# Running the passes of a down projection back and forth, and combining its accumulators on VectorE

### What is the reference?

```python
D_MODEL, SEQ, D_FF = 2048, 512, 8192
h2 = rms_norm(x, norm_mlp_pre[l])
a = jax.nn.relu(h2 @ w_up[l])
x = x + rms_norm((a * a) @ w_down[l], norm_mlp_post[l])
```

### What does the change do?

The order of the four passes is reversed in every second round. Two passes that follow each other across a round's end then have the same column and group; they accumulate in the same PSUM banks over twelve sets, and the products are read out once. This makes 56 products read out in place of 70: 14 copies, and 42 additions in place of 56. The eight combining operations of a column move from GpSimd to VectorE, one after each set in three of the last passes and five behind the last. Further, two activation loads are issued three sets later, the loads of the plain weights signal other semaphores, and the helper `is_early` is constant.

```diff
+PASSES = [(r,) + p for r in range(N_ROUND) for p in ((0, True), (0, False), (1, True), (1, False))[::-1 if r % 2 else 1]]
...
         def is_first(s):
-            return s // PER % 2 == 0
+            return PASSES[s // PER][2]
...
+        def opens(s):
+            p = s // PER
+            return p == 0 or PASSES[p - 1][1:] != PASSES[p][1:]
+        def closes(s):
+            p = s // PER
+            return s % PER == PER - 1 and (p + 1 == len(PASSES) or PASSES[p + 1][1:] != PASSES[p][1:])
+        def is_early(s):
+            return False
...
     (SyncE, loads)
                     for kk in (4, 5):
                         sp.dma_start(AF[kk][:], a_dram[kk][:, 0:4]).then_inc(ax_landed[kk], 16)
+                if n == PER + 3:
+                    for kk in (4, 5):
                         sp.dma_start(AS[kk][:], a_dram[kk][:, 4:7]).then_inc(ay_landed[kk], 16)
...
     (GpSimd)
-            def combine(cb, i):
-                o, y, op = COMBINE[i]
-                x = ACC[:, cb]
-                pool.wait_ge(prod_read, 7 * (2 * N_ROUND - 2 + cb) + (4 if i < 3 else 7))
-                if i:
-                    pool.wait_ge(block_ready, 8 * cb + i)
-                ptt(x[:, o], x[:, o], x[:, y], op).then_inc(block_ready, 1)
...
                 if not is_first(s):
                     third_sum(s)
-                for cb in range(2):
-                    first = N_SET - 3 * PER + 2 * PER * cb
-                    if first + 2 <= s < first + 5:
-                        combine(cb, s - first - 2)
-                    if s == first + 5:
-                        for i in range(3, 8):
-                            combine(cb, i)
...
     (VectorE)
+            def combine(cb, i):
+                o, y, op = COMBINE[i]
+                x = ACC[:, cb]
+                v.wait_ge(prod_read, N_PROD - (7 if cb == 0 else 0) - (3 if i < 3 else 0))
+                if i:
+                    v.wait_ge(block_ready, 8 * cb + i)
+                tt(x[:, o], x[:, o], x[:, y], op).then_inc(block_ready, 1)
...
             for s in range(N_SET):
-                if s + 3 < N_SET:
+                if s + 3 < N_SET and not is_early(s + 3):
                     two_sums(s + 3)
-                n = len(products_of(s))
-                for half, js in enumerate((range(0, 2), range(2, n))):
-                    for j in js if s % PER == PER - 1 and s >= 4 * PER else ():
+                n = len(products_of(s)) if closes(s) and not is_fresh(s) else 0
+                for half, js in enumerate((range(0, min(n, 2)), range(2, n))):
+                    for j in js:
                         gather(s, j)
                     down_lo(s + 2, half)
-            down_lo(N_SET + 2, 0)
-            down_lo(N_SET + 2, 1)
-            down_lo(N_SET + 3, 0)
-            down_lo(N_SET + 3, 1)
+                p, kk = s // PER - (len(PASSES) - 4), s % PER
+                if p in (1, 3) and kk < 3:
+                    combine(p // 2, kk)
+                if p == 2 and kk < 5:
+                    combine(0, 3 + kk)
+            for half in range(2):
+                down_lo(N_SET + 2, half)
+            for i in range(3, 8):
+                combine(1, i)
+            for half in range(2):
+                down_lo(N_SET + 3, half)
...
     (TensorE)
                   ins = down_mm(o[:, q], x, a, slice(q * P, q * P + P), WHD[s % 2][:, op], WLD[s % 2][:, op],
-                                  kk == 0, kk == PER - 1)
+                                  kk == 0 and opens(s), closes(s))
...
-                    if s % PER == PER - 1:
+                    if closes(s):
                         ins.then_inc(prod_done, 1)
```

More of the change, by code:

```diff
@@ L272, in build @@
         ax_landed, ay_landed = [sem(f"ax_landed{k}") for k in range(PER)], [sem(f"ay_landed{k}") for k in range(PER)]
-        wd_landed, plain_landed = [sem(f"wd_landed{k}") for k in range(3)], [sem(f"plain_landed{k}") for k in range(4)]
+        wd_landed = [sem(f"wd_landed{k}") for k in range(3)]
         wd_sum, wd_third, wd_hi, wd_lo, wd_done = (
@@ L297, in is_first, with column_of, pair_of, is_fresh @@
         def is_first(s):
-            return s // PER % 2 == 0
+            return PASSES[s // PER][2]
+        def column_of(s):
+            return PASSES[s // PER][1]
+        def pair_of(s):
+            return PASSES[s // PER][0] * PER + s % PER
         def products_of(s):
             return FIRST if is_first(s) else SECOND
+        def opens(s):
[4 more added lines that the diff above has]
+            return s % PER == PER - 1 and (p + 1 == len(PASSES) or PASSES[p + 1][1:] != PASSES[p][1:])
+        first_at, n_done, n_closed = [], [], 0
+        for s in range(N_SET):
+            first_at.append(n_closed)
+            n_done.append(2 * sum(not closes(x) for x in range(s)))
+            n_closed += len(products_of(s)) if closes(s) else 0
+        N_PROD, N_DONE = n_closed, 2 * sum(not closes(x) for x in range(N_SET))
         def first_product(s):
-            return 7 * (s // (2 * PER)) + (0 if is_first(s) else 4)
+            return first_at[s]
+        def is_fresh(s):
+            return PASSES.index(next(p for p in PASSES if p[1:] == PASSES[s // PER][1:])) in (s // PER, s // PER - 1) and s < 5 * PER
         def prod_banks(k):
             return (side if k % 4 < 2 else main)[:, 2 * (k % 2):2 * (k % 2) + 2]
+        def is_early(s):
+            return False
+        seconds = [s for s in range(N_SET) if not is_first(s)]
+        summed = [s for s in range(N_SET) if not is_early(s)]
+        thirds = [s for s in seconds if not is_early(s)]
+        raw_sets = [s for s in range(N_SET) if is_first(s) or not is_early(s)]
         def third_of(s):
-            return s // (2 * PER) * PER + s % PER
+            return seconds.index(s)
+        def raw_of(s):
+            return raw_sets.index(s)
         def used(s, half):
             if s >= N_SET:
-                return wd_done, 8 * N_ROUND * (PER - 1) + 2 * (s - N_SET) + half + 1
-            if s % PER == PER - 1:
+                return wd_done, N_DONE + 2 * (s - N_SET) + half + 1
+            if closes(s):
                 return prod_done, first_product(s) + (2 if half == 0 else len(products_of(s)))
-            return wd_done, 2 * (PER - 1) * (s // PER) + 2 * (s % PER) + half + 1
+            return wd_done, n_done[s] + half + 1
         def weights_of(s):
@@ L333, in pair_sums @@
         def pair_sums(s):
-            return TS[s % 2], RAWD[s % 3], RAWD[s % 3][:, slice(1, 3) if is_first(s) else slice(0, 2)]
+            raw = RAWD[raw_of(s) % 3]
+            return TS[s % 2], raw, raw[:, slice(1, 3) if is_first(s) else slice(0, 2)]
         def set_part(s, half):
@@ L342, in set_part @@
                 return TS[s % 2][:]
-            return RAWD[s % 3][:, 1:3] if is_first(s) else T3[third_of(s) % 2][:].unsqueeze(1)
+            return RAWD[raw_of(s) % 3][:, 1:3] if is_first(s) else T3[third_of(s) % 2][:].unsqueeze(1)
         def part_ops(s, half):
             return slice(2 * half, 2 * half + (1 if half and s < N_SET and not is_first(s) else 2))
-        N_PROD = 14 * N_ROUND
         def plain_banks(t):
@@ L416, in _ @@
                                  ).then_inc(raw_landed[s], 16)
-            for s in range(N_SET):
-                if s == 0:
+            for n, s in enumerate(raw_sets):
+                if n == 0:
                     sp.wait_ge(lo_ready, N_UNIT - 4)
-                elif s < 3:
-                    sp.wait_ge(lo_ready, N_UNIT - 3 + s)
-                else:
-                    sp.wait_ge(wd_sum, s - 2)
-                    if is_first(s - 3):
-                        sp.wait_ge(wd_lo, 2 * s - 5)
-                    else:
-                        sp.wait_ge(wd_third, third_of(s - 3) + 1)
-                if s == PER:
+                elif n < 3:
+                    sp.wait_ge(lo_ready, N_UNIT - 3 + n)
+                else:
+                    x = raw_sets[n - 3]
+                    if not is_early(x):
+                        sp.wait_ge(wd_sum, summed.index(x) + 1)
+                    if is_first(x):
+                        sp.wait_ge(wd_lo, 2 * x + 1)
+                    else:
+                        sp.wait_ge(wd_third, thirds.index(x) + 1)
+                if n == PER:
                     sp.wait_ge(a_stored, 16 * N_PAIR)
@@ L433, in _ @@
                         sp.dma_start(AF[kk][:], a_dram[kk][:, 0:4]).then_inc(ax_landed[kk], 16)
+                if n == PER + 3:
+                    for kk in (4, 5):
                         sp.dma_start(AS[kk][:], a_dram[kk][:, 4:7]).then_inc(ay_landed[kk], 16)
-                sp.dma_start(RAWD[s % 3][:], wdown[s // (2 * PER) % 2, s // (4 * PER) * PER + s % PER][:, weights_of(s)]
-                             ).then_inc(wd_landed[s % 3], 16)
+                r, w = slice(1 if is_early(s) else 0, 3), weights_of(s)
+                sp.dma_start(RAWD[n % 3][:, r], wdown[column_of(s), pair_of(s)][:, w.start + r.start:w.stop]
```

(61 more changed lines are left out.)

### What did one profiled run look like?

The page is one execution under the profiler, slowest core; times in us unless marked ns, Lnnn a source line. Parts: engine busy times, 40 slices in busy tenths (PEclk is TensorE's granted clock), DMA queues, the critical chain, the costliest instruction groups (busy, mean ns, idle before and its releaser), DMA issues.

```text
span 2441.1 us, 29976 instructions
## 1 busy us (share of the span) xinstructions
PE 2407.5 (99%) x11506; PEld 1955.5 (80%) x11506; DVE 1585.5 (65%) x1829; ACT 817.4 (33%) x1073; POOL 507.1 (21%) x482
## 2 busy tenths in 40 slices
PE   9999999999999999999999999999999999999988
PEld 7866887878888888888888888888888878777766
DVE  7875688887434442255444444455478888888898
ACT  5145223333422222243222222222245434333333
POOL 1120343431000000002122221222122222222364
PEclk9999999999999999999999999999999999999999
DMA  6431343433334444344557455544568585859453
GB/s 222 118 110 51 104 134 109 126 116 114 129 95 138 144 134 161 100 151 166 192 210 273 166 188 189 193 171 168 195 242 306 199 316 188 321 172 338 152 207 155
DMA packets 97340, 424.79 MB, mean 174 GB/s; under 512 B 19488, under 2 KB 19552, under 8 KB 86720
## 3 DMA queue, kind: packets, MB, share of 16 engines
q1 hardware_dynamic: 65760, 273.71, 33.5%
q0 software_dynamic: 10432, 78.55, 9.1%
q10 hardware_dynamic: 21024, 70.82, 8.1%
HBM read 346.95 MB, written 76.09 MB: 173 GB/s over the span
## 4 chain that ended last, share of the span: by engine, by line
PE 83%; DVE 11%; DMA 3%; issue 2%; ACT 1%; SPq 0%; DVEq 0%; ACTq 0%; POOL 0%
PE main L1897 20%; PE main L1899 20%; PE main L1898 20%; DVE wd_lo L1792 5%; DVE mlp_acc L1801 3%; DMA wd_raw<-wdown 2%; PE side L2215 2%; DVE wd_sums L1785 2%; PE side L2216 2%; PE side L2217 2%; PE main L2215 2%; PE main L2217 2%; PE main L2216 2%; PE side L2117 1%; PE side L2115 1%
## 5 line engine op out<-in xcount | busy, mean ns | idle before, releaser
L1897 PE MATMUL main<-h_hi,w_hi 128*128 128x512 f32 x1792 | 704.3, 393 | 2.2 <-DVE h_lo L1151 1.6
L1899 PE MATMUL main<-h_hi,w_lo 128*128 128x512 f32 x1792 | 697.9, 389 | 0.0
L1898 PE MATMUL main<-h_lo,w_hi 128*128 128x512 f32 x1792 | 697.5, 389 | 0.0
L1135 DVE TENSOR_TENSOR w_lo<-w_raw,w_hi 128x1024 fp32r<-128x1024 f32 x307 | 383.6, 1261 | 267.0 <-ACT w_hi L681 260.3
L681 ACT ACTIVATE w_hi<-w_raw 128x1024 fp32r<-128x1024 f32 x307 | 317.3, 1052 | 439.8 <-PE main L1899 337.0
L1897 PEld LDWEIGHTS main<-h_hi,w_hi 128*128 128x128 f32 x1792 | 336.4, 188 | 77.5 <-issue 5.1
L1899 PEld LDWEIGHTS main<-h_hi,w_lo 128*128 128x128 f32 x1792 | 336.4, 188 | 70.5
L1898 PEld LDWEIGHTS main<-h_lo,w_hi 128*128 128x128 f32 x1792 | 336.6, 188 | 67.9
L632 POOL TENSOR_TENSOR wd_third<-wd_raw 128x512 f32<-128x512 f32 x60 | 130.9, 2183 | 399.1 <-DMA wd_raw<-wdown 268.4
L1792 DVE TENSOR_TENSOR wd_lo<-wd_sums,wd_hi 128x1024 fp32r<-128x1024 f32 x120 | 187.5, 1562 | 33.6 <-ACT wd_hi L1059 33.4
L1059 ACT ACTIVATE wd_hi<-wd_sums 128x1024 fp32r<-128x1024 f32 x120 | 127.5, 1062 | 217.5 <-PE main L2217 90.1
(11 more groups left out here) (363 smaller groups left out, 3862.8 us busy)
## 6 DMA issues: line engine op xcount, KB each, us to landing
w_raw<-wstream SPq DMA_DIRECT2D x307, 512.0 KB, 3.7
wd_raw<-wdown SPq DMA_DIRECT2D x120, 768.0 KB, 5.3
a_scratch<-a_blocks_hi_lo POOLq DMA_DIRECT2D x30, 1792.0 KB, 8.9
a_first_group<-a_scratch ACTq DMA_DIRECT2D x30, 1024.0 KB, 8.8
a_second_group<-a_scratch ACTq DMA_DIRECT2D x28, 768.0 KB, 6.5
gate_scratch<-gate_stage ACTq DMA_DIRECT2D x16, 512.0 KB, 4.0
gate_attn<-gate_scratch POOLq DMA_DIRECT2D x8, 512.0 KB, 3.9
gate_ssm<-gate_scratch POOLq DMA_DIRECT2D x8, 512.0 KB, 4.6
```

The costliest lines, as they stand in the source:

```text
L1135: tt(WL[:, s], RAW[:, s], WH[:, s].bitcast(F32), ALU.subtract).then_inc(lo_ready, 1)
L1897: mm(o, wh, xh[:, k0 + k], start=first and k == 0, stop=False)
L1898: mm(o, wh, xl[:, k0 + k], start=False, stop=False)
L1899: ins = mm(o, wl, xh[:, k0 + k], start=False, stop=last and k == 3)
```

### How long did it take before?

| what | value |
|---|---|
| time of the profiled execution | 2442.78 us |
| span of its trace | 2441.1 us |
| TensorE busy in the span | 2407.5 us (99%) |
| VectorE busy | 1585.5 us (65%) |
| GpSimd busy | 507.1 us (21%) |
| TensorE busy, 2043 to 2162 us | 116.47 of 119 us |
| TensorE busy, 2281 to 2305 us | 20.68 of 24 us, granted clock 0.95 |
| TensorE busy, 2305 to 2342 us | 31.49 of 37 us, granted clock 0.96 |
| TensorE busy, 2342 to 2385 us | 39.34 of 43 us, granted clock 0.94 |
| TensorE busy, 2385 to 2405 us | 20.00 of 20 us, granted clock 1.00 |

### What was predicted before the run?

TensorE was taken to set the pace in the down projection, VectorE close behind. From 2442.9 us, 2.5 us for pass ends and 9.4 us net (15.9 - 6.5) in the last round gave 2431 us, range 2426 to 2437.

### What happened to the run time?

The kernel now needs 0.79% less time.

The changed kernel takes 2423.61 us, median of six runs (2423.24 to 2425.86), against 2442.73 us before (2442.21 to 2445.35). The ratio is 0.9921, 95% interval 0.9909 to 0.9934: 19.1 us less.

The account below looks back on a forecast made before the run.

Parts of the forecast that it names:

- That VectorE, not GpSimd's own queue, was what GpSimd's work delayed, and that moving it would pay: Last round: VectorE's sum of weights takes 3.24 us beside GpSimd's combining, usually 1.23 us; moving the combining removes the excess.
- The size of that term: Last round: 15.9 us of excess, 103.4 against 87.5 us, occurs only when GpSimd combines accumulators and would go.
- The price of sixteen operations on VectorE: Last passes: six operations in three-product passes cost 6.5 us; five in the four-product pass and the last five fit.
- The value of the new pass order: Down projection: removing four pass ends of about 0.64 us idle each, with 14 additions, gains 2.5 us.
- The tail after the last pass unchanged: After the last pass: no gain, as TensorE was continuously busy there and the final rows depend on it.

### Why was the prediction wrong?

A pass is six sets of matmuls for one half of the output, with four products (144 matmuls) or three (108); a round is four passes. At a pass end VectorE reads the finished products out of PSUM into their accumulators, and in the last three passes, 17 to 19, the accumulators are also combined.

**The main cause of the gain is that GpSimd no longer combines accumulators beside VectorE.** With the combination alone moved to VectorE the kernel took 2431.1 us against 2444.1 us before, about 13.4 of the 19.1 us. With GpSimd kept busy just as long by memsets, which read no on-chip memory, passes 17 to 19 lost 1.0 us instead of 20.8 us. So some 19.8 us of TensorE's loss came from VectorE operations that the combination on GpSimd held up. The Trainium skill states this in "SBUF — State Buffer", section "Who interferes with whom": a VectorE instruction with two inputs in on-chip memory contends with a GpSimd instruction that reads that memory, and not with one that only writes it. The traces agree: the same sum of weights took 3.2 us beside the combination, which reads, and 1.2 us beside the memsets, which only write.

Step by step:

- **That VectorE, not GpSimd's own queue, was what GpSimd's work delayed, and that moving it would pay: right.** The trace of before showed stretched VectorE operations beside the combination. The memsets, which fill GpSimd's queue for as long, exclude the queue.
- **The size of that term: wrong, 15.9 us where the runs show 19.8.** The prediction compared the last passes, first addition to first addition (103.4 us), with an earlier stretch of the same kinds of passes (87.5 us), and took the earlier one as undisturbed. It was not: its 360 matmuls need 81.6 us at 0.2266 us each. It held 3.1 us of losses, and the addition that ended it came late, at 2015.3 us, 0.2 us after the first matmul of the next pass, where the one at its beginning had come 2.6 us ahead of it (the pass had ended at 2015.1 us, not near 2018 us). Against the same count the last three passes lost 20.8 us.
- **The price of sixteen operations on VectorE: 6.5 us predicted, 7.8 us measured** (with the combination on VectorE cut to 4 of 512 columns, passes 17 to 19 lost 1.2 us in place of 9.0 us). The prediction held that the six in three-product passes pay and the five in the four-product pass are free. The six cost 4.6 us, the five 3.2 us. Spare time on average did not help them: the last of them and a sum of weights stretched to 2.31 us stood ahead of the read-out, which TensorE waited for. The two errors offset each other in part: net 11.8 us measured, 9.4 us predicted.
- **The value of the new pass order: 2.5 us predicted, 4.8 to 5.7 us in the traces.** In the changed kernel passes 5 to 16 lost 4.8 us less than before, and 5.7 us less with the combination put back on GpSimd. That kernel took 2437.4 us against 2444.1 us, about 6.4 us less, some 0.8 us of it by the deferred loads. For its size this is the step that was furthest off, by a factor of about two. It averaged TensorE's idle time over four pass ends, 0.64 us each, and counted the ends that go; its 2.5 us are all four ends, though it had said that one of them hardly cost anything. Pass ends are not alike: in rounds that VectorE reads out, a four-product end under heavy activation loads cost about 2 us, other four-product ends nothing, and three-product ends 1 us. Idle time also understated the loss: a round lost 4.2 us against the matmul count and showed 2.6 us of idle time. The new order removes two of the three dear ends, those after passes 6 and 14, because there the four-product pass with the loads now runs on into the next, and it removes two of the six three-product ends. The one dear end left, after pass 10, cost 3.8 us in the trace after; in the traces of the seven kernels that keep the full loads it cost from 1.9 to 3.8 us, so it is the least steady place, and what sets its size is open. With those loads cut to a quarter and a third in the kernel before, all dear ends vanished (12.5 us of losses became 5.8) and the kernel took 2436.4 us in place of 2443.5 us.
- **The deferred loads: given no value, worth 0.8 us in the trace.** The gap stood at the sixth set, but the weights that came late were those of the seventh: they took 11.07 us to land beside four activation loads, and 8.8 us beside two after the change. VectorE waited 5.5 us for them, and the low parts of the sixth set's weights stood behind that wait. With this part of the change alone the time does not move beyond its interval (ratio 0.9997, 0.9988 to 1.0007), but the 0.84 us gap of pass 0 went in the trace.
- **The tail after the last pass unchanged: right.** Its 192 matmuls took 43.68 us before and after, although the VectorE operations on the plain weights there fell from 2.3 to 1.2 us on average: they were off the path.

Both gains were forecast too small, and so the range missed: 2.5 + 9.4 = 11.9 us by its sum. The traces give 4.8 us for passes 5 to 16, 11.8 us for the last three and 0.8 us for pass 0, 17.4 us in all. Between the medians it is 19.1 us (interval 16 to 22 us).

### What carries over to other kernels?

Count the loss of a stretch against the number of matmuls times their undisturbed interval, pass by pass, and not against the idle time or another stretch that may be disturbed too; the unequal pass ends were plain in such a table. When GpSimd does elementwise work with operands in on-chip memory beside a tight VectorE, look whether VectorE's operations are stretched there: VectorE doing that work itself, at 1.2 us in place of 3.2 us, cost 7.8 us and saved 19.8. Ahead of a read-out that TensorE waits for, an in-order engine should hold nothing that can wait for a load or be put off.

### What did the runs show of the hardware that was not expected?

- GpSimd memsets of 2.7 and 3.5 us, 51.3 us in all, left VectorE's operations at 1.22 us, while combining operations of 2.8 to 3.4 us on the same queue stretched those that began beside them to between 3.2 and 3.4 us.
- Mostly the operation that had begun first kept its time. In the kernel before, 56 operations of VectorE on 128x1024 weights were already under way when a third sum began on GpSimd, and 53 of them still took 1.2 us; there the third sum took longer, 2.3 us where its shortest took 1.29 us. The additions that read PSUM were not lengthened either: eight of them began beside a third sum and took 1.22 us each, where operations with both inputs in on-chip memory mostly took 2.3 us.
- TensorE's clock fell after gaps of 2.1 to 3.8 us, though not after each of that size. A gap here is the time between two starts beyond 0.2266 us. In the kernel before, gaps of 1.6 and 2.1 us in pass 17 were followed by ten matmuls at up to 0.43 us apart in place of 0.2266, 1.7 us of loss without idle time. The granted clock between 2302 and 2305 us is 0.58, a mix of the two levels of 1.2 and 2.4 GHz:

```profile
2296.00:2299.00 3.00, 3.00 (x15) 1.00 0.55 223
2302.00:2305.00 3.00, 3.00 (x10) 0.58 0.59 229
```

TensorE is fully busy in both stretches, with 15 matmuls in the first and 10 in the second. Such slow stretches stood in each of passes 17 to 19 before, 1.7 us of loss each. After the change there were two of 1.7 us, at the end of pass 18 and after pass 10, and each followed a single gap of 2.1 or 2.2 us:

```profile
2105.00:2108.00 3.00, 3.00 (x9) 0.50 1.02 403
```

No fall followed a gap of 2.2 us at 2110 us in the kernel with only the combination moved (granted clock 1.00 from 2110 to 2113 us), nor three gaps of 1.6, 2.1 and 2.0 us in pass 17 of the kernel with the small loads. Gaps of 0.7 to 1.0 us, as at most pass ends, drew none in any trace. What decides between them these runs do not show.
